# A Trainium2 expert-mixture kernel: gated one-hots built by GpSimd instead of VectorE and ScalarE, and 30 more gathered picks in the first part

### What does this kernel compute?

```python
def peer(h, w_q, subkeys, u_tab, v_tab):     # 8 heads, top 16 of 128*128 experts, D = 1024
    q = (ht @ w_q).reshape(T, PEER_HEADS, 2, PEER_HALF)
    s = jnp.einsum('thpd,hpnd->thpn', q, subkeys)
    ...                                       # top-k on both halves, then on the 256 sums
    eidx = jnp.take_along_axis(cidx, pos, axis=-1)
    gate = jax.nn.softmax(sc, axis=-1)
    ...                                       # by blocks of 128 tokens: xi, ei, gi
        a = jax.nn.gelu(jnp.einsum('td,tkd->tk', xi, u_tab[ei]), approximate=False)
        return jnp.einsum('tk,tkd->td', gi * a, v_tab[ei])
```

### Which lines change?

The two one-hots of a group are no longer built by DVE over 8 tokens at once, with a pass by ACT that multiplies in the gates. POOL builds them, token by token: one comparison for the second index, and one comparison and multiplication for the first index and the gate, 16 instructions of 128x128 a group. The semaphore between ACT's pass and PE is gone, and PE waits for POOL's. On POOL these stand in one queue with the gathers, which are now issued step by step: a step's groups first, then the u rows and v rows of its picks. `pace` changes so that 146 picks instead of 116 have been met at the end of the dots part: 28 in each of the second and third stage instead of 16, 42 in the fourth instead of 36, and 15/16 a step in the value part instead of 6/5.

```diff
--- before.py
+++ after.py
@@ -1273,10 +1273,10 @@
     if stage == 0:
         return 12 + 9 * (r + 1) // 8
     if stage in (1, 2):
-        return 48 + 16 * (stage - 1) + (r + 1) // 2
+        return 48 + 28 * (stage - 1) + 7 * (r + 1) // 8
     if stage == 3:
-        return 80 + 9 * (r + 1) // 8
-    return 116 + 6 * (i - STEPS + 1) // 5
+        return 104 + 21 * (r + 1) // 16
+    return 146 + 15 * (i - STEPS + 1) // 16
 
 
 def picks_by(i):
@@ -1384,7 +1384,7 @@
 
     with phase(nc, f"q_full q_out s_full s_out keys_full keys_out w_landed*2 late_landed*2 u_landed*{U_SLOTS} u_ready dots_full "
                    f"gelu_done act_stored*{ACT_SLOTS} iota_made chain_v summed soft_ready exp_ready decoded choice_full "
-                   "choice_out hot_ready gated gates_full gates_out gates_stored*2 dotted gelu_ready weight_ready "
+                   "choice_out hot_ready gates_full gates_out gates_stored*2 dotted gelu_ready weight_ready "
                    "dve_added v_landed*4 w_in_landed*2 g_landed*2 weighed tile_done") as (block, S):
         @block.sync
         def _(sp):
@@ -1459,18 +1459,39 @@
                 u_gather(p)
             for p in range(V_ROWS):
                 v_gather(p)
-            for k in range(PICKS + LAG):
+            def one_hot(n):
+                t = n // GROUPS
+                pool.wait_ge(S.choice_out, t + 1)
+                if n >= 2:
+                    pool.wait_ge(S.gates_full, 2 * (n - 1))
+                for tok in range(HOT):
+                    at = n % GROUPS * HOT + tok
+                    pool.tensor_scalar(hot_j[:, n % 2, tok], iota, chosen[:, 1, at:at + 1], None, ALU.is_equal)
+                    e = pool.tensor_scalar(hot_i[:, n % 2, tok], iota, chosen[:, 0, at:at + 1], chosen[:, 2, at:at + 1],
+                                           ALU.is_equal, ALU.mult)
+                e.then_inc(S.hot_ready, 1)
+
+            def next_u(k):
                 if k + U_ROWS == P:
                     pool.wait_ge(S.decoded, 2)
                 if k + U_ROWS < PICKS:
                     pool.wait_ge(S.dotted, k + 1)
                     u_gather(k + U_ROWS)
-                p = k - LAG
-                if p < 0:
-                    continue
+
+            def next_v(p):
                 if p + V_ROWS < PICKS:
                     pool.wait_ge(S.dve_added, p + 1)
                     v_gather(p + V_ROWS)
+
+            for k in range(picks_by(-1)):
+                next_u(k)
+            for i in range(LAST):
+                for n in groups_at(i):
+                    one_hot(n)
+                for k in range(picks_by(i - 1), picks_by(i)):
+                    next_u(k)
+                for p in range(rows_by(i - 1), rows_by(i)):
+                    next_v(p)
 
         @block.tensor
         def _(pe):
@@ -1519,7 +1540,7 @@
                 mm.then_inc(S.choice_full, 1)
 
             def place_gates(n):
-                pe.wait_ge(S.gated, n + 1)
+                pe.wait_ge(S.hot_ready, n + 1)
                 for half in range(2):
                     if n >= 1:
                         pe.wait_ge(S.gates_out, 2 * n + half - 1)
@@ -1598,13 +1619,6 @@
                     act.wait_ge(S.hot_ready, GROUPS * t)
                 nc.scalar.activation(chosen, m.ps[:, 4, 0:3 * P].rearrange("p (s t) -> p s t", s=3), ACT.Copy)\
                     .then_inc(S.choice_out, 1)
-
-            def apply_gate(n):
-                act.wait_ge(S.hot_ready, n + 1)
-                for tok in range(HOT):
-                    one, at = hot_i[:, n % 2, tok], n % GROUPS * HOT + tok
-                    e = nc.scalar.activation(one, one, ACT.Copy, scale=chosen[:, 2, at:at + 1])
-                e.then_inc(S.gated, 1)
 
             def gates_out(n):
                 g = n // 2
@@ -1648,8 +1662,6 @@
                         softmax(GATHERED + decode_at(i)[0])
                     if decode_at(i - 3) is not None and decode_at(i - 3)[1] == 2:
                         choice_out(decode_at(i - 3)[0])
-                    for n in groups_at(i - 1):
-                        apply_gate(n)
                 for half in halves_by(i - 1):
                     activate(half)
 
@@ -1732,19 +1744,6 @@
                     c(dve.tensor_tensor(index[:, t * P:(t + 1) * P], row_f, pair[:, 1], ALU.add))
                 dve.sem_inc(S.decoded, 1)
 
-            def one_hot(n):
-                t = n // GROUPS
-                dve.wait_ge(S.choice_out, t + 1)
-                if n >= 2:
-                    dve.wait_ge(S.gates_full, 2 * (n - 1))
-                grid = [P, HOT, P]
-                toks = slice(n % GROUPS * HOT, (n % GROUPS + 1) * HOT)
-                axis = iota.unsqueeze(1).to_broadcast(grid)
-                c(dve.tensor_tensor(hot_j[:, n % 2], chosen[:, 1, toks].unsqueeze(2).to_broadcast(grid), axis,
-                                    ALU.is_equal))
-                dve.tensor_tensor(hot_i[:, n % 2], chosen[:, 0, toks].unsqueeze(2).to_broadcast(grid), axis,
-                                  ALU.is_equal).then_inc(S.hot_ready, 1)
-
             def turn(i):
                 dve.wait_ge(S.u_landed[i % U_SLOTS], 16 * (i // U_SLOTS + 1))
                 if i >= 2:
@@ -1810,8 +1809,6 @@
                     if decode_at(i) is not None:
                         t, part = decode_at(i)
                         decode(GATHERED + t, best[0], part)
-                    for n in groups_at(i):
-                        one_hot(n)
                     if head_at(i) is not None:
                         t, h, part = head_at(i)
                         choose(GATHERED + t, h, best[0], part)
```

### Where does the old version spend its time?

How to read it: one execution, slowest core, us unless ns; L and a number is a source line. 1 busy time by engine, 2 the same in 40 slices (tenths; PEclk the granted TensorE clock), 3 DMA queues, 4 the chain that set the end, 5 groups by cost and what they waited for, 6 DMA issues and landing times. The chain is left out here.

```text
span 4601.9 us, 42282 instructions
## 1 busy us (share of the span) xinstructions
PE 4165.8 (91%) x14022; PEld 2358.7 (51%) x14022; DVE 3175.1 (69%) x6012; ACT 938.6 (20%) x2042; POOL 1365.3 (30%) x1267
## 2 busy tenths in 40 slices
PE   7997779898999999999997678989999999999997
PEld 2556757555656554444443344755565564444443
DVE  3885755899888875655653454689888886655655
ACT  1212212102535330000002352210253451000000
POOL 0003600243111344545421240024211144544542
PEclk9998889999999999999998789999999999999998
DMA  6875854697767899999979573569776699999995
GB/s 203 273 248 160 274 167 83 208 318 273 256 223 251 304 371 390 387 391 383 391 272 310 175 214 96 126 215 330 257 251 222 237 351 373 392 386 389 386 390 216
DMA packets 613063, 1281.93 MB, mean 279 GB/s; under 512 B 41784, under 2 KB 356280, under 8 KB 606574
## 3 DMA queue, kind: packets, MB, share of 16 engines
q1 hardware_dynamic: 405944, 627.91, 41.2%
q0 software_dynamic: 147456, 536.94, 32.6%
q10 hardware_dynamic: 59448, 114.40, 6.6%
HBM read 1174.96 MB, written 238.36 MB: 307 GB/s over the span
## 5 line engine op out<-in xcount | busy, mean ns | idle before, releaser
L1511 PE MATMUL ps<-hT,arena 128*128 128x384 f32 x4096 | 1379.3, 496 | 89.4 <-DVE arena L1754 89.0
L1511 PEld LDWEIGHTS ps<-hT,arena 128*128 128x128 f32 x4096 | 783.7, 194 | 632.4 <-DVE arena L1754 92.1
L1451 POOL DMA_INDIRECT arena<-in_peer_v,small x512 | 551.7, 1078 | 1410.4 <-DVE mod_shift L1781 1318.6
L1447 POOL DMA_INDIRECT arena<-in_peer_u,small x512 | 590.6, 1154 | 778.5 <-DVE tail L1763 449.5
L1558 PE MATMUL ps<-arena 128*128 128x512 f32 x1536 | 693.4, 613 | 85.2 <-DMA arena<-in_peer_v 85.2
L1558 PE MATMUL ps<-arena,mod_scale 128*128 128x512 f32 x1536 | 664.4, 593 | 0.0
L1781 DVE SCALAR_TENSOR_TENSOR mod_shift<-arena,tail,mod_shift 128x1024 f32<-128x1024 f32 x508 | 651.4, 1282 | 12.2 <-DVE h L1726 1.0
L1763 DVE CUSTOM_DVE_ANT_0 arena<-arena,h 128x1024 f32<-128x1024 f32 x512 | 617.0, 1214 | 16.8 <-DMA arena<-in_peer_u,small 13.1
L1558 PEld LDWEIGHTS ps<-arena 128*128 128x128 f32 x1536 | 300.5, 197 | 476.4 <-issue 474.5
L1558 PEld LDWEIGHTS ps<-arena,mod_scale 128*128 128x128 f32 x1536 | 292.5, 190 | 366.7 <-issue 366.0
L1788 DVE TENSOR_TENSOR arena<-arena 128x384 f32<-128x384 f32 x128 | 71.2, 556 | 535.0 <-DMA arena<-act_rows 535.0
(11 more groups left out here) (299 smaller groups left out, 3891.2 us busy)
## 6 DMA issues: line engine op xcount, KB each, us to landing
u_blocks<-in_peer_u SPq DMA_DIRECT2D x128, 1024.0 KB, 12.9
arena<-u_blocks SPq DMA_DIRECT2D x256, 512.0 KB, 5.4
arena<-in_peer_v SPq DMA_DIRECT2D x128, 1024.0 KB, 12.4
act_rows<-arena ACTq DMA_DIRECT2D x256, 192.0 KB, 4.2
gate_rows<-arena ACTq DMA_DIRECT2D x48, 1024.0 KB, 6.8
arena<-gate_rows SPq DMA_DIRECT2D x32, 1536.0 KB, 40.8
arena<-in_w_mod SPq DMA_DIRECT2D x72, 512.0 KB, 6.3
arena<-in_peer_w_q SPq DMA_DIRECT2D x64, 512.0 KB, 11.6
```

Of the source, the lines that this page charges most:

```text
L1447: pool.indirect_dma_start(u_rows[:, p % U_ROWS], None, u_table, at).then_inc(m.u_landed[p % U_ROWS], 16)
L1451: pool.indirect_dma_start(v_rows[:, p % V_ROWS], None, v_table, at).then_inc(m.v_landed[p % V_ROWS], 16)
L1511: mm = pe.matmul(m.ps[:, i % 4, 0:ND], u_turned[:, i % 2, k], m.hT[:, k, N0:N], start=(k == 0), stop=(k == KD - 1))
```

### How fast was the old version?

| | |
|---|---|
| median of 3 runs | 4606.71 us (4606.09 to 4613.48) |
| profiled execution | 4603.73 us, span 4601.9 us |
| busy share | PE 91%, DVE 69%, ACT 20%, POOL 30% |
| PE idle before the dots' multiplies, both layers | 89.4 us, nearly all of it for the turned block (L1754) |
| PE idle before the value part's multiplies, both layers | 85.2 us, all of it for the table's DMA |
| second layer's dots part, 3200 to 3740 us: PE busy | 513.7 of 540 us |
| same stretch, DVE / POOL busy | 466.2 / 115.1 us, DMA 233 to 268 GB/s |
| 3740 to 3930 us (end of dots, begin of values) | DMA share 1.00, 373 GB/s |
| first and last value multiply, second layer | about 3852 and 4571 us |
| dot product of one pick on DVE (L1763) | 1214 ns |

### Faster or slower?

Change in run time: +13.3%.

The changed kernel takes 5223.83 us (median of 4 runs, 5220.53 to 5225.97) against 4606.81 us before (median of 4): a ratio of 1.1334, 95% interval 1.132 to 1.1348, or 617 us slower.

A forecast was written before the change was run, and what follows sets the result against it. The prediction took PE to bind the value part again, with a POOL loss in the fourth stage. Its terms, -45 -5 +10 = -40 us a layer, gave 4607 - 80 = 4527 us, range 4475 to 4600.

The forecast's parts named there:

- The value part: Value part: 15/16 picks a step instead of 6/5 let PE bind again, about 0.38 us a block, 45 us a layer.
- the two rows that it names: Value part: PE at 5.58 us a block with DMA engines full, and 5.11 near the end with hardly any gathers.
- The gain from relieving DVE: Dots part: DVE loses 116 us a layer, gets 75 us of picks; gain at most 5 us a layer.
- POOL's price of an operation: Dots part: 16 small POOL operations a group at 290 to 398 ns, 4.6 to 6.4 us a group.
- The way of adding: Fourth stage: POOL's groups, 3.7 to 5.1 us, plus gathers, 2.9 us, against a step of about 6.4 us.
- the prediction's own sum by steps: Fourth stage: 0.8 groups and 2.6 gathers make 6.6 to 8 us of POOL against about 6.4 us a step.
- a loss in the fourth stage alone: Fourth stage: POOL's groups and gathers exceed the step, beside the densest DMA; a loss of 10 us a layer.
- The strongest way to the other side: Three stages follow POOL at 0.6 us an operation, 9.6 us a group; time near 4690 us; slower overall given 0.15.
- the 50 us of gains: Per layer: 45 us in the value part and 5 us in the dots part.

### Why was the prediction wrong?

The main cause of the 617 us is POOL's time for the one-hots. The first part of the mixer has four stages, and in the last three POOL now builds the one-hots. Cut by tokens, a group of eight takes POOL 13.3 us, 16 groups a stage 213 us, and with the gathers in the same queue POOL is busy 260 to 316 us of stages in which PE needs about 200. PE then waits for POOL's last operation, 519 us over both layers. With the new pace alone, DVE and ACT building as before, the kernel took 4552.5 us; with POOL building it takes 5223.8; so at the new pace the building on POOL makes +671, and the pace alone -55.

**The value part was right.** The prediction reckoned that fewer gathers free the DMA engines and let PE bind again at 5.1 us a block, 45 us a layer. Measured are 5.12 us a block, PE busy 662 of 662 us, and 48 us a layer. Its gain of 0.38 us a block does not follow from the two rows that it names, though: 5.58 less 5.11 is 0.47, 55 us a layer over its 117 blocks.

**The gain from relieving DVE was a small side term that no run shows by itself.** The prediction took 116 us of one-hots a layer off DVE, gave it 75 us of picks, and counted 5 us for PE. DVE's busy time fell by 2 to 18 us a stage, and PE waited for POOL instead. Without the move, the 30 picks made the dots part 18 us a layer longer.

**The term that failed is POOL's price of an operation.** The prediction took 290 to 398 ns, from a cast and a two-input operation of the same size, and so 4.6 to 6.4 us a group. A comparison with one scalar took 589 ns and one with a multiplication 786, undisturbed: 11.0 us a group. The way of adding was right: 13.3 us a group and 1.3 us a gather (1.05 busy, the rest a gap before it), put into the prediction's own sum by steps (16 groups in 26 steps of 6.4 us before, in the fourth stage in 20 steps of 6.8), give an estimated 107 us for the second and the third stage each and 145 for the fourth, and measured are 100, 102 and 154. At its own price it found a loss in the fourth stage alone, 10 us. What an operation of another kind takes on this engine said little about this one. With constants in place of two of the three scalars the queue still took 13.0 us a group, as new gaps between the operations took up what they saved, so those scalars did not set the queue's time. With the same elements in two instructions of 1024 columns instead of 16 of 128, and the scalars of one token for all eight, a group took 6.85 us and the kernel 4672 us. Those instructions took 2863 and 3783 ns undisturbed, and a straight line through the two sizes gives an estimated 264 or 358 ns an instruction and 2.5 or 3.3 ns a column. Before the change DVE did 1024 columns of a comparison of two tiles in about 1.2 us, 1.2 ns a column with everything.

The Trainium skill, "GPSIMD Engine Reference", section "Engine selection", says that one-input work on GpSimd runs at roughly line rate. The trace disagrees for these operations: 2.5 and 3.3 ns a column against about 1.2 on DVE.

**A second part of that term was left out: POOL and DVE hold each other up.** At 128 columns an operation of POOL that overlapped one of DVE's dot products or adds took 999 ns instead of 595, or 1537 instead of 787; in all 2.3 of the 13.3 us a group. The Trainium skill, "GPSIMD Engine Reference", section "Key points", says that GpSimd shares its SBUF interfaces with VectorE, with contention against instructions of VectorE that have two SBUF inputs or run in a 2-port perf mode. The trace agrees on the first: dot product and add read two tiles, and beside nothing but the transpose, which reads one, POOL's operations took 590 and 786 ns, no longer than undisturbed. Whether any of them ran in that mode no run here shows.

**The strongest way to the other side was the right mechanism with the wrong size.** It said that at 0.6 us an operation POOL would set the pace and the time end near 4690 us, and it was held unlikely. The means were 0.69 and 0.97 us. Its sum was too low by its own terms: 1.5 us over all of its 70 steps is 105 us a layer, less the 50 us of gains 55, so about 4717 us and not 4690; with its 4 us in the 20 steps of the fourth stage it is about 4815. It also priced a gather at 1.1 us, which is about its busy time, without the gap before it, and it took the pace as a gain whoever binds. With POOL building, the pace cost 107 us: POOL's building alone, at the old pace, took 5117 us in one run.

### What carries over to other kernels?

Before work moves to an engine that looks idle by its share (POOL was busy 30%), add up that engine's queue for one stage, with a row of the very operation, at its size; where no row has it, the range must reach a multiple of the nearest one. A loop over small slices pays the price of an instruction every time: on POOL the same elements in 2 instead of 16 instructions gave back 552 of the 671 us that the building cost there. The kernel before held a hint of that price: a two-input operation of POOL took 398, 826, 1039 and 1252 ns for 128, 384, 512 and 640 columns, 184 ns and 1.67 ns a column. A change in two halves is worth timing in halves: here one gained 55 us alone and lost 107 us beside the other.

### What did the runs show of the hardware that was not expected?

- A long POOL operation was hardly held up by DVE: in the kernel with two operations of 1024 columns a group, the 84 second operations that overlapped one of DVE's dot products or adds averaged 3956 ns, the other 12 took 3786. There the wait lies more on the other side. The 114 dot products that met one of POOL's wide operations averaged 1405 ns and the others 1213, and the adds 1701 (93 of them) against 1280. DVE's 8-column `TENSOR_SCALAR` (L1693) took 223 ns in the 60 cases clear of them and 818 ns in the 20 that met one, up to 1698. One of those 20, from the timeline, ends with POOL's operation:

```profile
3453.44 2.86 POOL L1468 TENSOR_SCALAR mod_scale<-h 128x1024 f32<-128x1024 f32 x1
3454.64 1.70 DVE L1693 TENSOR_SCALAR h<-h 128x8 f32<-128x8 f32 x1
```

- Meeting is not enough for a wait. In that kernel 70 dot products began and ended inside one of POOL's wide operations: 49 of them took 1175 to 1227 ns, as undisturbed, and 21 took 1526 to 2127. In the changed kernel it mattered who began first: of the 187 second operations of POOL that met a dot product or an add, the 122 that began after it averaged 1840 ns and the 65 that began before it 967, against 787. What decides the other cases no run shows.

- PE, once it waited, also ran slower. In the stages in which it waited for POOL, 96 times for 5.4 us on average and 9.8 at most, the mean granted clock was 0.81 to 0.86 instead of 0.96 to 0.98, between its levels of 1.2 and 2.4 GHz, and the products that place the gates took 411 ns on average instead of 275, the longest 583. Busy time of PE in the fourth stage rose from 201 to 237 us with the same work. While groups were being built POOL's queue had no gap over 0.31 us, so the slower products did not hold it up there; what they cost in the other steps no run here separates.
